# A diffusion trunk layer on eight cores: the third block group a scan step sooner, two tables later on ACT, four row transfers for six

### Which function is being tuned?

```python
def chunked_gated_delta(q, k, v, beta, log_alpha, s0):   # run forward and on reversed tokens
    ...
    g = jnp.cumsum(blk(log_alpha), axis=-1)
    diff = g[..., :, None] - g[..., None, :]
    dec_strict = jnp.where(strict, jnp.exp(jnp.where(strict, diff, 0.0)), 0.0)
    ...
    a_mat = jnp.eye(CHUNK, dtype=jnp.float32) + jnp.einsum('bhnid,bhnjd->bhnij', kb, k) * dec_strict
    u_val = lax.linalg.triangular_solve(a_mat, vb, left_side=True, lower=True, unit_diagonal=True)
    w_key = lax.linalg.triangular_solve(a_mat, kb * jnp.exp(g)[..., None], left_side=True,
                                        lower=True, unit_diagonal=True)
    ...
    def step(s, inp):
        u_c, w_c, qk_c, qd_c, ke_c, dl_c = inp
        v_new = u_c - jnp.einsum('bhcd,bhde->bhce', w_c, s)
        o_c = jnp.einsum('bhcd,bhde->bhce', qd_c, s) + jnp.einsum('bhij,bhje->bhie', qk_c, v_new)
        s = s * dl_c + jnp.einsum('bhcd,bhce->bhde', ke_c, v_new)
        return s, o_c
```

### Which lines change?

Four edits. (1) In the scan on VectorE, `lanes_in(2)` goes from step 0 to step 1; `lanes_end(1)` and the clearing of the buffer for group 2 go from step 2 to step 1; `lanes_end(2)` goes from step 6 to step 5. (2) ACT exponentiates table 7 at window unit 14 (was 13) and table 8 at unit 16 (was 14), and scales the query taps at unit 17 (was 16). (3) The gate rows are also written to DRAM twice over (`twice_d`), so each table's even rows are read with one transfer for each chunk in place of two: four transfers for a table in place of six. (4) The transposes of the gate logits are split: five tiles at the old place in unit 5, the other four two contraction steps later.

```diff
-QUERY_TAPS = 16
-LEVEL_EXPS = {9: 4, 11: 5, 12: 6, 13: 7, 14: 8}
+QUERY_TAPS = 17
+LEVEL_EXPS = {9: 4, 11: 5, 12: 6, 14: 7, 16: 8}
...
+    twice_d = nc.dram_tensor("twice_d", (TD, 2, CH), F32, kind="Internal").ap()
...
-                    for o in (0, Q):
-                        sp.dma_start(gbA[t % 4][even, :, o:o + Q], rows[:, even].unsqueeze(0)
-                                     .broadcast_to([Q, 2 * H, Q])).then_inc(s[f"level_in{t % 4}"], 16)
+                    sp.dma_start(gbA[t % 4][even], twice_d[t * 2 * H:(t + 1) * 2 * H, c].unsqueeze(0)
+                                 .broadcast_to([Q, 2 * H, CH])).then_inc(s[f"level_in{t % 4}"], 16)
...
             sp.dma_start(grow_d, grow[:]).then_inc(s["grow_out"], 16)
+            for r in range(2):
+                sp.dma_start(twice_d[:, :, Q * r:Q * r + Q], grow[:].rearrange("p (c n) -> p c n", c=2)[:, :, 0:Q]
+                             ).then_inc(s["grow_out"], 16)
...
-            sp.wait_ge(s["grow_out"], 16)
+            sp.wait_ge(s["grow_out"], 48)
...
-                pool.wait_ge(s[f"level_in{t % 4}"], 96 * (t // 4 + 1))
+                pool.wait_ge(s[f"level_in{t % 4}"], 64 * (t // 4 + 1))
...
-                if x == 0:
-                    lanes_in(2)
                 if x in (1, LAST - 3):
                     lanes_out(1 if x == 1 else 2)
-                if x == 2:
-                    lanes_end(1)
+                    lanes_end(1 if x == 1 else 2)
+                if x == 1:
+                    lanes_in(2)
                     lanes_zero(2)
                     lanes_unit(2)
-                if x == LAST - 2:
-                    lanes_end(2)
...
-                for t in range(TT_):
+                for t in range(5):
+                    M(ps[:, TAB_PS, 288 + 16 * t:304 + 16 * t], abT[:, t * P:t * P + P], mat("ident")[0:16, 0:16],
+                      start=True, stop=True)
+
+            def table_turn_end():
+                for t in range(5, TT_):
                     last = M(ps[:, TAB_PS, 288 + 16 * t:304 + 16 * t], abT[:, t * P:t * P + P], mat("ident")[0:16, 0:16],
                              start=True, stop=True)
                 last.then_inc(s["abt_ready"], 1)
...
-            beside = {(2, 4): window_squares, (5, 1): table_turn, (5, 7): table_sums, ...
+            beside = {(2, 4): window_squares, (5, 1): table_turn, (5, 3): table_turn_end, (5, 7): table_sums, ...
```

More of the change, by code:

```diff
@@ L1887, in pairs @@
                 last.then_inc(s["kk_done"], 1)
-            beside = {(2, 4): window_squares, (5, 1): table_turn, (5, 7): table_sums, (6, 4): table_rows, (6, 7): lambda: pairs(0), (7, 1): lambda: pairs(1),
+            beside = {(2, 4): window_squares, (5, 1): table_turn, (5, 3): table_turn_end, (5, 7): table_sums, (6, 4): table_rows, (6, 7): lambda: pairs(0), (7, 1): lambda: pairs(1),
                       (8, 1): lambda: pairs(2), (8, 3): lambda: pairs(3)}
```

### What does the profiler show before the change?

The page is one execution under the profiler, slowest core; times in us unless marked ns, Lnnn a source line. Parts: engine busy times, 40 slices in busy tenths (PEclk is TensorE's granted clock), DMA queues, the critical chain, the costliest instruction groups (busy, mean ns, idle before and its releaser), DMA issues.

```text
span 604.4 us, 12118 instructions; the slowest of 8 cores (590.8 to 604.4 us)
## 1 busy us (share of the span) xinstructions
PE 533.7 (88%) x4798; PEld 488.1 (81%) x4798; DVE 396.9 (66%) x909; ACT 248.8 (41%) x529; POOL 253.6 (42%) x228
## 2 busy tenths in 40 slices
PE   0469999989999969979999997989859999999993
PEld 0248899989999959978778885869859999999982
DVE  2356677646668679962888885952246767676763
ACT  3544342355324435241343433343756344444213
POOL 0100007000185424598505999400455678787400
PEclk9979999989999979977999998697988999999997
DMA  8988310231355997762676765299835787876001
GB/s 240 324 252 248 122 41 31 78 114 71 73 126 146 197 283 219 197 236 89 186 261 229 244 226 192 86 278 316 301 125 149 262 259 257 260 260 228 1 2 39
DMA packets 60300, 109.48 MB, mean 181 GB/s; under 512 B 24524, under 2 KB 36372, under 8 KB 59732
## 3 DMA queue, kind: packets, MB, share of 16 engines
q1 hardware_dynamic: 57652, 103.99, 55.5%
q10 hardware_dynamic: 2592, 4.72, 2.1%
HBM read 101.64 MB, written 7.05 MB: 180 GB/s over the span
## 4 chain that ended last, share of the span: by engine, by line
PE 60%; DVE 14%; POOL 7%; DMA 6%; ACT 5%; SPq 4%; issue 3%; ACTq 0%; DVEq 0%
PE ps L2158 9%; PE ps L1790 9%; PE ps L2191 7%; PE ps L2004 6%; PE ps L1918 4%; PE ps L1792 4%; PE ps L2160 4%; POOL lanes_late L778 3%; DMA araw<-wts 3%; POOL ptmp L775 3%; SPq L515 3%; PE ps L2100 3%; DVE acc L1323 3%; PE ps L2170 2%; DMA low_d<-gbL 2%
## 5 line engine op out<-in xcount | busy, mean ns | idle before, releaser
L802 POOL TENSOR_TENSOR flow<-fraw,fhigh 128x1024 fp32r<-128x1024 f32 x40 | 94.1, 2374 | 75.4 <-ACT fhigh L1082 75.4
L1790 PE MATMUL ps<-hH,wH 128*128 128x384 f32 x216 | 76.2, 353 | 4.5 <-ACT zp L919 2.4
L1792 PE MATMUL ps<-hL,wH 128*128 128x384 f32 x216 | 73.7, 341 | 0.0
L1678 DVE SCALAR_TENSOR_TENSOR fa<-ps,cst,fa 128x120 f32<-128x120 f32 (+1 forms) x176 | 60.7, 345 | 6.2
L1790 PE MATMUL ps<-hH,wL 128*128 128x384 f32 x216 | 50.0, 340 | 0.0
L2191 PE MATMUL ps<-prod,fraw 128*128 128x144 f32 x352 | 47.5, 289 | 1.4 <-DVE prod L1697 1.4
L1790 PEld LDWEIGHTS ps<-hH,wH 128*128 128x128 f32 x216 | 41.1, 190 | 7.5 <-issue 5.1
L2158 PE MATMUL ps<-h2s,fhigh 128*128 128x356 f32 x160 | 46.8, 363 | 0.0
L2191 PEld LDWEIGHTS ps<-prod,fraw 128*128 128x128 f32 x352 | 44.3, 190 | 1.5 <-issue 1.5
L775 POOL TENSOR_TENSOR ptmp<-XT,lanes_late 128x207 f32<-128x207 f32 (+15 forms) x54 | 32.8, 608 | 29.8 <-DVE lanes_late L1449 25.7
L1918 PE MATMUL ps<-uW,raw 128*128 128x212 f32 (+1 forms) x192 | 40.8, 375 | 0.5 <-ACT zcx L1019 0.5
(11 more groups left out here) (316 smaller groups left out, 1247.2 us busy)
## 6 DMA issues: line engine op xcount, KB each, us to landing
fraw<-wts SPq DMA_DIRECT2D x66, 512.0 KB, 5.0
raw<-wts SPq DMA_DIRECT2D x37, 512.0 KB, 8.0
wF<-wts SPq DMA_DIRECT2D x28, 512.0 KB, 8.9
kv<-tok_d SPq DMA_DIRECT2D x18, 512.0 KB, 5.4
araw<-wts SPq DMA_DIRECT2D x16, 512.0 KB, 10.3
X<-xT SPq DMA_DIRECT2D x4, 1152.0 KB, 13.0
tok_d<-stage ACTq DMA_DIRECT2D x18, 256.0 KB, 3.9
wX<-wts SPq DMA_DIRECT2D x4, 512.0 KB, 13.8
```

Source lines behind the costliest of these rows:

```text
L802: gp.tensor_tensor(flow[SPLIT[j] % FRING][:], fraw[SPLIT[j] % FRING][:], fhigh[j % HI_SLOTS][:].bitcast(F32), ALU.subtract).then_inc(s["fl ...
L1678: last = V.scalar_tensor_tensor(out, lat[:, dx:dx + COLS, rows_in], w(dy, dx), out, ALU.mult, ALU.add)
L1790: last = M(bank3(side, n), lhs, hH[k][:, c], start=(k == 0 and not lo), stop=bool(lo and k == KT - 1))
L1792: M(bank3(side, n), lhs, hL[k][:, c], start=False, stop=False)
```

### How fast was the old version?

| what | value |
|---|---|
| time, median of 3 runs | 624.99 us |
| the 3 runs | 608.71, 624.99, 632.37 us |
| the profiled execution's own time | 606.15 us |
| its span on the slowest core | 604.4 us (eight cores: 590.8 to 604.4 us) |
| TensorE busy | 533.7 us (88%) |
| VectorE / ACT / GpSimd busy | 66% / 41% / 42% |
| chain of waits, by engine | TensorE 60%, VectorE 14%, GpSimd 7%, DMA 6%, ACT 5% |

### What happened to the run time?

Run time went up by 0.68%.

The change makes the kernel slower by 0.7%: the ratio of after to before is 1.0068, 95% interval 1.0035 to 1.0102, which is about 4 us of 610. The medians of all 21 runs each (624.26 after and 612.10 us before) lie further apart, since they also hold runs in which a part of the chip ran at a lower clock; the ratio leaves those out, and the rows of after are those of core 1 (mean clock 0.936), whose rows stand above for before, and not of core 2, the slowest one (0.906).

What follows compares the result with a forecast made beforehand. Bounds: TensorE to about 190 us, VectorE from about 200 us, then both alternating in the scan. Sum 3.5 - 1.5 - 4 - 2 + 1.5, 2.5 us faster; predicted 621 us, between 603 and 632, within 2% at 0.72.

Steps and rivals of the forecast that it cites:

- The wait for GpSimd goes: Scan step 5: VectorE's 3.55 us wait for GpSimd's third group disappears; step priced at 1.5 us less.
- Step 1 costs 3.5 us: Scan step 1: a transpose and memset moved in from step 2 cost 3.5 us more; step 2 changes by nothing.
- The clock gives 4 us back: Stretch after the step 5 stall: TensorE back at full clock returns some 5 us, counted as 4 for step 1.
- The table transfers give 2 us: VectorE's 2.30 us wait for the store ahead of table 8: a third fewer row packets take 2 us off.
- The split turn costs 1.5 us: Gate-logit transposes: ACT's exponentials, started two steps later, hold TensorE about 1.5 us longer.
- The prediction's own way to the other side: Stalls in step 1 and at the split turn lower the clock: about 8 us slower, 633 us; over 2% slower 0.11.

### Why was the prediction wrong?

A gain of 2.5 us was forecast, and the kernel became about 4 us slower (ratio 1.0068, interval 1.0035 to 1.0102). The main cause is the scan. To begin the elimination of the last diagonal blocks (the third group) on GpSimd a step sooner, VectorE's copies for it were moved into scan step 1. They make that step 4.20 us longer, TensorE waits for VectorE there, and its clock falls behind that wait as it had fallen behind the one that was removed. Steps 1 to 6 take 99.04 us in place of 94.83. With the scan edit alone they took 99.00 us; with the other edits alone 95.20 us.

1. *The wait for GpSimd goes.* Right. VectorE no longer waits 3.55 us for it in step 5. The saving there is 1.39 us (1.5 was forecast), as the closing transpose of 1.93 us now stands in that step too.
2. *Step 1 costs 3.5 us.* Right in kind, a little small: it is 4.20 us. In step 2, an even one, TensorE has four groups of small transposes of its own (2.1 us), and VectorE's extra work had cost 0.7 us there at most (15.31 us with it before the change, 14.63 us without it where the scan edit ran with the first of the three transposes left in step 0); in step 1 TensorE has none, and the work lies bare.
3. *The clock gives 4 us back.* This is the step that failed. It counted 5 us won with the clock in step 6, behind the wait that goes, and 1 us lost behind the new wait in step 1. Step 6 did become 6.50 us shorter, and its clock rose from 0.60 to 1.00 on core 1. Of this about 4.7 us are the clock's: in runs that kept the old order of the scan, step 6 took 16.43 to 16.47 us on six of the seven cores on which the clock had not fallen there (17.69 us on the seventh), against 21.13 in the median before. The remaining 1.8 us, down to 14.63, are by the trace VectorE's, which waits only 1.2 to 1.9 us on those cores in this step (3.5 us after): its closing transpose has left the step, and GpSimd's window products (12.3 us of them in step 6 before, none after) no longer run beside its multiplications. One of these at full clock, with the three other edits alone (core 3) and with the change (core 7):

```profile
375.57 1.89 DVE L1551 TENSOR_TENSOR TX<-XN,cst 64x256 f32<-64x256 f32 x1
```

```profile
384.60 0.63 DVE L1551 TENSOR_TENSOR TX<-XN,cst 64x256 f32<-64x256 f32 x1
```

   What went wrong is the 1 us. Step 2 became 6.39 us longer: it now runs at 0.59, behind a wait of 2.05 us in step 1. Against the 14.63 us that it took at full clock, the fallen clock costs 7.1 us there. When VectorE was merely held in step 1, with nothing moved, the same happened: with a wait of 2.79 us the clock fell on all eight cores and step 2 took 19.49 us in the median, with one of 1.51 us it fell on one core and step 2 took 14.92. The Trainium skill, in "TensorE: Matmul & The Clock Gate", section "What's actually happening", has the clock follow how busy the engine has lately been. The trace agrees in the fall: on core 1 of the changed kernel the clock is 1.00 (2.4 GHz) in step 1 up to the end of the wait and falls right behind it. In the return it differs: the clock then stays at 0.50 (1.2 GHz) for 20.3 us, and TensorE is busy for 19.92 us of them.

```profile
core 1: us, PE busy (x) PEld busy (x) DVE busy (x) ACT busy (x) POOL busy (x), PEclk, DMA share, GB/s
298.20:310.60 12.40, 12.40 (x201) 9.45 (x200) 10.63 (x18) 5.71 (x18) 0.00 (x0) 1.00 0.73 265
310.60:312.70 2.10, 0.05 (x5) 0.03 (x1) 1.97 (x7) 0.07 (x1) 0.92 (x4) 1.00 0.35 55
313.20:333.50 20.30, 19.92 (x181) 16.70 (x180) 11.48 (x28) 6.32 (x19) 18.03 (x30) 0.50 0.43 157
```

4. *The table transfers give 2 us.* A gain of that size came, but not there, so the forecast size is luck. VectorE's wait for the store ahead of the last decay table stayed (2.30 and 2.58 us). What was won is 3.08 us between the end of VectorE's elimination of the first group (group 0) and the first copy of the scan's blocks. Before, GpSimd's sums for the window ran beside VectorE's first elimination instructions for the second group (group 1), sixteen in all, which took 9.86 us in the median; now those sums are mostly done when VectorE comes there, and they take 6.78. Core 0 of the kernel before, first GpSimd, then VectorE:

```profile
249.18 2.63 POOL L747 TENSOR_TENSOR PT<-qd,SC 128x1440 f32<-128x1440 f32 x1 [4.27 <-DMA qd<-gwin_d]
```

```profile
249.28 2.57 DVE L1465 TENSOR_TENSOR ptmp<-XT,lanes_late 128x31 f32<-128x31 f32 x1
```

   and core 0 after:

```profile
246.39 2.63 POOL L750 TENSOR_TENSOR PT<-qd,SC 128x1440 f32<-128x1440 f32 x1 [4.53 <-DMA qd<-gwin_d]
...
250.92 1.58 POOL L754 TENSOR_TENSOR PT<-PT,win 128x640 f32<-128x640 f32 x1
```

```profile
252.25 0.30 DVE L1468 TENSOR_TENSOR ptmp<-XT,lanes_late 128x31 f32<-128x31 f32 x1
```

   VectorE's instruction is the same. Before, it starts 0.10 us behind one of GpSimd's and ends with it, after 2.57 us; after, it starts 0.25 us ahead of the end of another, and takes 0.30 us. The Trainium skill, in "SBUF — State Buffer", section "Who interferes with whom", says that a VectorE instruction with two inputs in SBUF contends with a GpSimd instruction that reads SBUF; the trace agrees, with these 2.57 and 0.30 us. GpSimd was sooner, as ACT, whose tanh it had waited for 7.05 us on this core, came sooner (1.36 us after). The prediction had put what ACT saves here at nothing, since VectorE, and not TensorE with its wait for ACT (5.19 us before, gone after), sets the end there. Which of the two edits did this, the later exponentials or the fewer transfers, was not tried apart.
5. *The split turn costs 1.5 us.* Right in kind, but the cost is twice the forecast: split alone, the transposes of the gate logits delay ACT's ninth copy of transposed keys by 3.0 us and the first copy of the scan's blocks by 3.2 us. TensorE's wait for ACT went from 2.02 to 5.60 us, as ACT's exponentials (4.9 us from the first to the copy of keys that TensorE waits for) now start only when TensorE has nothing left to do but wait for them. That this wait lowers the clock, as the prediction feared, adds little: on core 1 the clock was at 0.50 for 3.4 us there before and for 6.8 us after, but 3.8 us of the latter lie in the wait itself.

The terms by what the stages measured: 4.2 lost in step 1, 1.4 won in step 5, 6.4 lost in step 2 and 6.5 won in step 6, 3.1 won ahead of the scan, 3.0 lost at the turn. That is 2.6 us slower. Steps 3 and 4, at which the prediction put nothing, lost 1.5 us more wherever the third group was begun in step 1; with them it is 4.1 us, near the measured 0.7%. The prediction's own way to the other side, by which the new wait in step 1 lowers the clock and the kernel becomes 8 us slower, had this mechanism; it overshot, as it let nothing come back in step 6.

The traces point to the cause of 0.9 us of that last loss, in step 4. GpSimd, done sooner with the third group, also comes sooner to its window products, which now run in step 4 and before the change began in step 5. Beside them VectorE's multiplication into `vb`, with two inputs in SBUF, takes longer. With the scan edit alone it took 2.74 to 3.71 us in step 4 on the seven cores on which the step took 15.47 to 16.44 us; on the eighth it took 1.98 us and the step 15.03, as before the change (1.80 to 2.02, and 15.03). No run sets this apart. Cores 1 and 7 of that run:

```profile
362.25 3.07 DVE L1557 TENSOR_TENSOR vb<-kv,SC 128x512 f32<-128x512 f32 x2
```

```profile
354.47 1.90 DVE L1557 TENSOR_TENSOR vb<-kv,SC 128x512 f32<-128x512 f32 x2
```

### What carries over to other kernels?

When a wait is removed behind which the clock had fallen, ask where the engine will next stand still before counting the clock as won: here about 4.7 us came back with it in one step and 7.1 us were lost in another. Work that is moved to another step of an alternating loop must be priced against the slack of that step; VectorE's transpose of 1.97 us and memset of about 1 us cost 0.7 us at most in a step in which TensorE had transposes of its own, while in the step beside it, together with another transpose of 1.25 us, they cost 4.2 us. An engine that is done sooner also starts its next work sooner, and what runs beside that work has to be priced too: here step 4 became 0.9 us longer where the two met. A table of stage times over all cores, from the same boundary instructions in both traces, finds such an exchange that a comparison of totals hides.

### What was not expected of the hardware?

Half a microsecond more of waiting went with 7 us more in the step behind it. Scan step 2 took 14.92 us in the median behind a wait of TensorE of 1.51 us in step 1 (VectorE held there by three more transposes, nothing moved), and 22.09 us behind one of 2.05 us (the scan edit alone). The length of this wait is not all that counts: behind one of 1.06 us (the scan edit with one transpose left in step 0) the clock still fell on three of eight cores, and behind one of 2.08 us it was down for only 6.8 us on one of eight with the scan edit alone (20 us on most); what set those cores apart stays open.

With fewer and larger table packets (19,940 under 512 bytes in place of 24,524) GpSimd summed the first tables with hardly a pause, and its sums then met more of VectorE's convolution. The four multiply-adds of one key/value block took 5.46 us on core 1 before and 6.35 us after (3.13 us in an earlier block, with GpSimd idle), and the two multiplications ahead of them 1.00 and 2.52 us. The time to the end of the first group's elimination hardly shows it (0.06 us):

```profile
177.31 1.00 DVE L1321 TENSOR_SCALAR acc<-zp,wqk 128x1024 f32<-128x1024 f32 x2
178.34 5.46 DVE L1323 SCALAR_TENSOR_TENSOR acc<-zp,wqk,acc 128x1024 f32<-128x1024 f32 x4
```

```profile
181.54 2.52 DVE L1324 TENSOR_SCALAR acc<-zp,wqk 128x1024 f32<-128x1024 f32 x2
184.10 6.35 DVE L1326 SCALAR_TENSOR_TENSOR acc<-zp,wqk,acc 128x1024 f32<-128x1024 f32 x4
```

The first pair is the kernel before, the second the changed one.
